# Attention of a two-layer decoder step: jobs by two query heads of both key heads, and sample memory values computed by token

## The diff under test

Window jobs of the prompt go by block n and pair gp of query heads, for both key heads, where they went by block and key head. The key head selects the row half of the array in the scores, and the column half in the values; the matmuls now alternate between halves. The same order is given to the scores and values of the prompt's memory jobs. In sample memory jobs the probabilities become the stationary operand, so that the values come out with tokens on partitions; ScalarE copies them to SBUF, and TensorE transposes them one unit later.

```diff
         for lag, work in ((0, ("scores", j)), (2, ("event", "probs", j, 0)), (3, ("pv", j))):
             after.setdefault(2 * j + lag, []).append(work)
+        if JOBS[j][0] == "smem":
+            after.setdefault(2 * j + 4, []).append(("turn", j))
...
+            def by_token(l, j):
+                act.wait_ge(pvt_mm, 2 * l + JOBS[j][1] + 1)
+                act.activation(otok[:, :], ps[:, 3, 0:256], ACT.Copy).then_inc(pvt_cp, 1)
...
                 elif kind == "pmem":
                     pe.wait_ge(mkT_cp, 2)
-                    for s, h in enumerate(SEGMENT_HEADS):
+                    for s in (0, 2, 1, 3):
+                        h = SEGMENT_HEADS[s]
                         r = slice(64 * (h % 2), 64 * (h % 2) + 64)
                         last = pe.matmul(ps_sc[:, s, :], qmT[r, h // 2, 128 * idx:128 * idx + 128],
                                          mkT[r, l, h // 2, :], start=True, stop=True)
                 elif kind == "pwin":
-                    n, kv = idx
-                    r = slice(64 * kv, 64 * kv + 64)
-                    for g in range(4):
-                        last = pe.matmul(ps_sc[:, g, 0:128 * (n + 1)], qT[r, g, 128 * n:128 * n + 128],
-                                         kvT[r, 0, 0:128 * (n + 1)], start=True, stop=True)
+                    n, gp = idx
+                    for g in range(2):
+                        for kv in range(2):
+                            r = slice(64 * kv, 64 * kv + 64)
+                            last = pe.matmul(ps_sc[:, 2 * kv + g, 0:128 * (n + 1)], qT[r, 2 * gp + g, 128 * n:128 * n + 128],
+                                             kvT[r, 0, 0:128 * (n + 1)], start=True, stop=True)
...
                 if kind == "smem":
                     pe.wait_ge(ld_memv, 16 * (2 * l + idx + 1))
-                    for b in range(4):
-                        for p in range(2):
-                            c = 128 * p + 32 * b
-                            for t in range(2):
-                                last = pe.matmul(ps[:, 3, c:c + 32], mem_v[:, b, t, 128 * p:128 * p + 128],
-                                                 pT[:, t, 32 * b:32 * b + 32], start=t == 0, stop=t == 1)
+                    for t in range(2):
+                        for b in range(4):
+                            last = pe.matmul(ps[32 * b:32 * b + 32, 3, 0:256], pT[:, t, 32 * b:32 * b + 32],
+                                             mem_v[:, b, t, :], start=t == 0, stop=t == 1)
+                    last.then_inc(pvt_mm, 1)
+                    return
                 elif kind == "pmem":
                     pe.wait_ge(mem_cp, 3 + l)
-                    for s, h in enumerate(SEGMENT_HEADS):
-                        out = ps[64 * (h % 2):64 * (h % 2) + 64, 3, 128 * (h // 2):128 * (h // 2) + 128]
+                    for first in (0, 1):
                         for t in range(2):
-                            last = pe.matmul(out, mv[:, l, t, 64 * h:64 * h + 64], pT[:, t, 128 * s:128 * s + 128],
-                                             start=t == 0, stop=t == 1)
+                            for s in (first, first + 2):
+                                h = SEGMENT_HEADS[s]
+                                out = ps[64 * (h % 2):64 * (h % 2) + 64, 3, 128 * (h // 2):128 * (h // 2) + 128]
+                                last = pe.matmul(out, mv[:, l, t, 64 * h:64 * h + 64], pT[:, t, 128 * s:128 * s + 128],
+                                                 start=t == 0, stop=t == 1)
                 elif kind == "pwin":
-                    n, kv = idx
+                    n, gp = idx
                     for t in range(n + 1):
-                        last = pe.matmul(ps[64 * kv:64 * kv + 64, 3, :], kvtok[:, 1, t, 64 * kv:64 * kv + 64],
-                                         pT[:, t, :], start=t == 0, stop=t == n)
+                        for kv in range(2):
+                            last = pe.matmul(ps[64 * kv:64 * kv + 64, 3, 0:256], kvtok[:, 1, t, 64 * kv:64 * kv + 64],
+                                             pT[:, t, 256 * kv:256 * kv + 256], start=t == 0, stop=t == n)
...
+            def turn_values(l, j):
+                pe.wait_ge(pvt_cp, 2 * l + JOBS[j][1] + 1)
+                for p in range(2):
+                    last = pe.transpose(ps[:, 3, 256 + 128 * p:256 + 128 * p + 128], otok[:, 128 * p:128 * p + 128], ident[:, :])
+                last.then_inc(pv_mm, 1)
```

More of the change, by code:

```diff
@@ L187, in beside_units @@
     after[9].append(("event", "conv", 0, 0))
-    order = {"pv": 0, "event": 1, "scores": 2}
+    order = {"pv": 0, "turn": 0, "event": 1, "scores": 2}
     for w in after:
@@ L315, in build_trunk @@
         kstage = take("kstage", [P, 4, 2, 256])
+        otok = take("otok", [P, 256])
         mem_kT_at = place["at"]
@@ L449, in build_trunk @@
         pv_mm = sem("pv_mm")
+        pvt_mm = sem("pvt_mm")
+        pvt_cp = sem("pvt_cp")
         o_hi = sem("o_hi")
@@ L558, in attention_out @@
             if kind == "pwin":
-                n, kv = idx
-                h = slice(64 * kv, 64 * kv + 64)
-                return [(oah, oal, lambda b: b[h, :, 128 * n:128 * n + 128],
-                         ps[h, 3, :].rearrange("p (g t) -> p g t", t=128))]
+                n, gp = idx
+                return [(oah, oal, lambda b: b[:, 2 * gp:2 * gp + 2, 128 * n:128 * n + 128],
+                         ps[:, 3, 0:256].rearrange("p (g t) -> p g t", t=128))]
             parts = []
@@ L567, in attention_out @@
                         h = slice(64 * a, 64 * a + 64)
-                        src = ps[h, 3, 128 * p:128 * p + 128].rearrange("p (b c) -> p b c", c=32)[
+                        src = ps[h, 3, 256 + 128 * p:256 + 128 * p + 128].rearrange("p (b c) -> p b c", c=32)[
                             :, :, (2 * p + a) * 8:(2 * p + a) * 8 + 8]
@@ L1040, in mixer @@
                     for work in SLOTS.get(i, ()):
-                        if work[0] == "pv":
+                        if work[0] == "pv" and JOBS[work[1]][0] == "smem":
+                            by_token(l, work[1])
+                        elif work[0] in ("pv", "turn"):
                             o_copy(l, work[1])
@@ L1274, in scores @@
                     dve.wait_ge(tr_mm, (l if j else l - 1) * N_EVENTS + EVENT_NO[e] + 1)
-                nmax, shift = small[:, 8:8 + n], small[:, 12:12 + n]
                 if l == 0 and JOBS[j] == ("pwin", (0, 0)):
@@ L1281, in scores @@
                     mask = mask_win[:, 256 - w:256].unsqueeze(1).to_broadcast([P, n, w])
-                    nsink = sink_p[:, l, 4 * idx[1]:4 * idx[1] + 4]
+                    nsink = sink_p[:, l, :].rearrange("p (a g) -> p a g", g=4)[:, :, 2 * idx[1]:2 * idx[1] + 2]
                     link(dve.scalar_tensor_tensor(sc[:, 0:n, 0:w], ps_sc[:, 0:n, 0:w], SCALE, mask, ALU.mult, ALU.add))
@@ L1290, in scores @@
                 link(dve.tensor_scalar(small[:, 4:4 + n], small[:, 0:n], -1.0, None, ALU.mult))
[L1291 to L1297, removed]
+                v = lambda c: small[:, c:c + 4].rearrange("p (a b) -> p a b", b=2)
+                link(dve.tensor_tensor(v(8), v(4), nsink, ALU.min))
+                dve.tensor_tensor(v(12), v(8), nsink, ALU.subtract).then_inc(sc_cp, 1)
             def normalise(l, j):
@@ L1447, in mixer @@
                     for work in SLOTS.get(i, ()):
-                        if work[0] == "pv":
+                        if work[0] == "turn" or work[0] == "pv" and JOBS[work[1]][0] != "smem":
                             o_low(l, work[1])
@@ L1981, in mixer @@
                             values(l, work[1])
+                        elif work[0] == "turn":
+                            turn_values(l, work[1])
                         elif work[0] == "event":
```

## The computation

```python
# window attention, 8 query heads on 2 key heads (4 each), blocks of 128 queries,
# keys of the own and the previous block; a learned sink per head
sc = einsum('bnqkgd,bnjkd->bnkgqj', qb, kband) * 64 ** -0.5      # masked to 128 keys back
m  = maximum(max(sc), sink); e = exp(sc - m)
p  = e / (sum(e) + exp(sink - m))
o_a = einsum('bnkgqj,bnjkd->bnqkgd', p, vband)
# memory attention, 4 heads of 64, 256 memory tokens (shared by the prompt, own for each sample sequence)
o_m = softmax(qm @ km.T * 64 ** -0.5) @ vm
merged = sig(gate_a)*(o_a @ p_attn) + sig(gate_c)*(o_c @ p_conv) + sig(gate_m)*(o_m @ p_mem)
x = layer_norm(ALPHA * x + merged @ w_o)
```

## Baseline

| | |
|---|---|
| median of 3 runs | 1629.81 us (1623.01 to 1631.67) |
| the profiled execution | 1625.78 us, its span 1624.0 us |
| TensorE busy | 1560.5 us (96%) |
| TensorE weight loads | 1380.2 us (85%) |
| VectorE busy | 1122.2 us (69%) |
| ScalarE busy | 924.6 us (57%) |
| GpSimd busy | 140.5 us (9%) |
| mean granted TensorE clock | 0.983 of full speed |
| chain that ended last | TensorE 89%, VectorE 4%, DMA 3% |
| DMA | 253 GB/s over the span |

### Its profile

One profiled execution on the slowest core, in us unless ns is written; L12 is line 12 of the kernel. 1 busy time (PEld: TensorE's weight loads), 2 busy tenths in 40 slices (PEclk: granted clock), 3 DMA queues, 4 the chain that ended last, 5 costly groups with the idle time before them and its releaser, 6 DMA issues.

```text
span 1624.0 us, 22705 instructions
## 1 busy us (share of the span) xinstructions
PE 1560.5 (96%) x8999; PEld 1380.2 (85%) x8999; DVE 1122.2 (69%) x1026; ACT 924.6 (57%) x954; POOL 140.5 (9%) x183
## 2 busy tenths in 40 slices
PE   7999999799999799999889999999999999999996
PEld 7999899699999699989768888888888888888785
DVE  5545557544444535565778888888888888888997
ACT  4544444433333454444467777777767777767775
POOL 4103012200002202000500000000000000030000
PEclk9999999899999899999999999999999999999998
DMA  9736449244444245344369999999999999999981
GB/s 301 250 127 197 123 148 393 82 155 156 150 143 150 89 145 161 106 120 141 118 249 366 366 383 364 335 369 366 381 342 366 371 373 376 323 382 388 379 329 59
DMA packets 224826, 410.86 MB, mean 253 GB/s; under 512 B 8401, under 2 KB 110177, under 8 KB 223153
## 3 DMA queue, kind: packets, MB, share of 16 engines
q1 hardware_dynamic: 216848, 380.13, 66.9%
q0 software_dynamic: 7872, 29.26, 5.2%
HBM read 390.84 MB, written 20.48 MB: 253 GB/s over the span
## 4 chain that ended last, share of the span: by engine, by line
PE 89%; DVE 4%; DMA 3%; ACT 2%; POOL 1%; issue 1%; SPq 0%; POOLq 0%; ACTq 0%; DVEq 0%
PE ps L1717 11%; PE ps L1718 11%; PE ps L1719 11%; PE ps L2146 10%; PE ps L2148 10%; PE ps L2147 10%; PE ps L2130 5%; PE ps L2132 5%; PE ps L2131 5%; DMA raw<-in_ffn_w_gate_dram 2%; PE ps L2157 1%; PE ps L1866 1%; DMA raw<-in_w_mem_k_dram 1%; PE ps L1840 1%; PE ps L1903 1%
## 5 line engine op out<-in xcount | busy, mean ns | idle before, releaser
L1194 DVE TENSOR_TENSOR low<-raw,high 128x2048 fp32r<-128x2048 f32 x264 | 603.6, 2291 | 96.4 <-ACT high L870 95.1
L870 ACT ACTIVATE high<-raw 128x2048 fp32r<-128x2048 f32 x264 | 505.9, 1919 | 206.0 <-PE ps L2148 126.4
L1717 PE MATMUL ps<-xh,high 128*128 128x320 f32 x1088 | 345.3, 317 | 19.4 <-DVE xl L1408 17.2
L1204 DVE TENSOR_TENSOR low<-raw,high 128x2048 fp32r<-128x2048 f32 (+1 forms) x91 | 206.7, 2275 | 212.6 <-ACT high L863 212.5
L1718 PE MATMUL ps<-xh,low 128*128 128x320 f32 x1088 | 339.4, 312 | 0.0
L1719 PE MATMUL ps<-xl,high 128*128 128x320 f32 x1088 | 339.1, 312 | 0.0
L2146 PE MATMUL ps<-high,xeh 128*128 128x512 f32 (+1 forms) x768 | 292.0, 380 | 2.7 <-DVE low L1194 1.7
L2148 PE MATMUL ps<-high,xel 128*128 128x512 f32 (+1 forms) x768 | 288.6, 376 | 0.0
L2147 PE MATMUL ps<-low,xeh 128*128 128x512 f32 (+1 forms) x768 | 287.5, 374 | 0.0
L863 ACT ACTIVATE high<-raw 128x2048 fp32r<-128x2048 f32 (+1 forms) x91 | 172.2, 1892 | 166.8 <-PE ps L1719 142.0
L1717 PEld LDWEIGHTS ps<-xh,high 128*128 128x128 f32 x1088 | 207.6, 191 | 32.5 <-issue 22.0
(11 more groups left out here) (354 smaller groups left out, 1688.2 us busy)
## 6 DMA issues: line engine op xcount, KB each, us to landing
raw<-in_exp_w_gate_dram SPq DMA_DIRECT2D x88, 1024.0 KB, 6.3
raw<-in_exp_w_up_dram SPq DMA_DIRECT2D x88, 1024.0 KB, 6.4
raw<-in_exp_w_down_dram SPq DMA_DIRECT2D x88, 1024.0 KB, 6.2
raw<-in_w_in_dram SPq DMA_DIRECT2D x37, 1024.0 KB, 5.4
ybuf<-zeros POOLq DMA_DIRECT2D x12, 1024.0 KB, 17.5
raw<-in_ffn_w_gate_dram SPq DMA_DIRECT2D x11, 1024.0 KB, 5.3
raw<-in_ffn_w_up_dram SPq DMA_DIRECT2D x11, 1024.0 KB, 5.3
raw<-in_w_o_dram SPq DMA_DIRECT2D x8, 1024.0 KB, 5.1
```

The costliest lines, as they stand in the source:

```text
L870: act.activation(high[(N_DENSE + m) % HI_RING][:, :], raw_moe[s][:, :], ACT.Copy).then_inc(hi_done, 1)
L1194: dve.tensor_tensor(low_moe[s][:, :], raw_moe[s][:, :], high[(N_DENSE + m) % HI_RING][:, :].bitcast(F32), ALU.subtract).then_inc(lo_done, 1)
L1204: dve.tensor_tensor(low[n % RING][:, cols], raw[n % RING][:, cols], high[n % HI_RING][:, cols].bitcast(F32), ALU.subtract).then_inc(lo_don ...
L1717: pe.matmul(out, wh, ah, start=first, stop=False)
```

## Measured

The edit saved 1.5% of the run time.

The changed kernel took 1603.15 us (median of 4, 1600.43 to 1605.09) against 1626.98 us before in the same comparison: ratio 0.9851, 95% interval 0.9817 to 0.9886, which is 24.2 us faster, with an interval from 18.5 to 29.8 us. The forecast was 1612 us with a range from 1604 to 1621: the direction held, and the time lies 0.85 us under the range.

What follows compares the result with a forecast made beforehand. The prediction took TensorE to bound the mixers, where the change acts. Its terms, 8.1 + 3.2 + 5.2 + 1.6 = 18.1 us, off 1629.8 us gave 1611.7, forecast as 1612 us, between 1604 and 1621.

Steps and rivals of the forecast that it cites:

- TensorE bounds the mixers, so what the jobs lose comes off the span: Mixers of both layers: TensorE busy all 50 us between 650 and 700 us, so attention job savings shorten the span.
- Sample memory values, 2.0 us a job: Sample memory values: 3.49 us falls to about 1.02 us plus 0.44 us of transposes; 8.1 us over four jobs.
- Window scores, 3.2 us: Window scores, second block: 1.92 us falls to 1.1 us, 0.8 us in four jobs; first block gains nothing.
- Window values, 5.2 us: Window values: second block 1.86 us falls to 1.0 us, first block gains half that; 1.3 us times four.
- Prompt memory values, 1.6 us: Prompt memory values: each job, 1.51 us before, loses 0.4 us, four times.
- Prompt memory scores, nothing: Memory scores of the prompt, 1.14 us before: no gain, since weight loads look like their floor.
- The extra trip to ScalarE should cost TensorE nothing: Sample memory values: the trip to ScalarE and back has a whole weight unit to finish, so no TensorE cost.
- The slower outcome: Mixers: halves not side by side, only 8.1 us gained, turned values late some 5 us at four turns: about 1642 us; slower 0.03.
- the subtraction at the end, 1629.8 less 18.1: Whole kernel: starting time 1629.8 us less the summed job savings of 18.1 us gives 1611.7 us.

Runs made afterwards that it cites:

- the second comparison: The changed kernel once more, no edit, timed beside the kernel before: 1605.16 us (median of 5) against 1625.36 us, ratio 0.9875.

## Looking back

### Why the direction was right and the time fell just under the range

The main cause: TensorE never waits for long in the mixers, the parts of the two layers that hold the attention, and the change takes 21.1 us out of its queue there. The kernel got 24.2 us faster in the first comparison (interval 18.5 to 29.8) and 20.2 us in a second one (17.4 to 23.1). The two mixers together account for 19.5 us of that in the first pair of traces: from the first attention scores to the sample window values the first lasted 179.5 us and then 169.1 us, the second 178.0 and then 169.0 us. In the second pair they account for 18.1 us, since there the changed kernel entered its second mixer at half clock. With the sample memory part of the change alone the mixers got 10.1 us shorter and the kernel 11.4 us faster; with only the grouping by halves, 9.5 us and 9.9 us. They add up to the whole.

- **"TensorE bounds the mixers, so what the jobs lose comes off the span"** held for most of it and not one for one. The job times fell by 10.55 us in the second mixer, and the mixer by 9.02 us. After the last window scores TensorE depends on ScalarE and VectorE, which do the softmax and the merge of the outputs: in the kernel before it resumed 12.56 us after those scores, and in every trace with the new window jobs 12.29 us after them. One window values job lies in that stretch. It lost 0.85 us, the stretch lost 0.27 us, and TensorE's wait for the merge grew from 0.6 to 1.2 us.
- **Sample memory values, 2.0 us a job**: measured 2.49 and 2.42 us less in the matmuls, and 0.22 us more in transposes, so 2.2 us a job. The matmuls came out as the scores of the same job, which have the same shape, had promised (1.00 and 1.07 us for a forecast of 1.02). The transposes were priced at 0.44 us, from a row that shows four transposes; two cost 0.22 us. The term was 8.1 us and measured 8.9.
- **Window scores, 3.2 us**: the second block went from 1.92 to 1.06 us as forecast. The first block had been given nothing, on the argument that weight loads were its floor; it went from 1.08 to 0.65 us, 0.43 us in each of four jobs. The term measured 5.1 us. The argument was wrong: eight instructions that load 128-wide weights on 64 rows took 0.65 us when the job held both halves, 81 ns each, where they took 135 ns on one half. On one half they started one by one, on two in pairs, each pair 0.11 us after the last, so the loads of the two halves ran side by side as well.
- **Window values, 5.2 us**: 1.86 to 1.01 us and 1.00 to 0.58 us, together 5.1 us. **Prompt memory values, 1.6 us**: 1.51 to 1.02 us, 2.0 us. **Prompt memory scores, nothing**: 1.14 us before and after; in both orders each half has four instructions.
- **"The extra trip to ScalarE should cost TensorE nothing"** held nearly: the transposes waited for nothing. But it is they that now signal the end of the job, a whole weight unit later, and the next load into the buffer of the sample memory values waits for that signal. It was issued at 624.1 us and landed 9.1 us later, when TensorE already waited (0.2 us; before it had been issued 16 us ahead of its use). A wait of 0.3 us for ScalarE's copy of the probabilities is new too. With the merge and small gaps this is 1.5 us a mixer, 3.1 us in all, that the sum didn't have.
- **The slower outcome** that was feared, halves that don't run side by side and turned values that come late by some 5 us each, came in neither part.
- **The step that failed** is the subtraction at the end, 1629.8 less 18.1: the sum of the job times was taken as all that changes, the starting time was too high, and the range left only 8 us on the fast side. Between 1611.7 and the measured 1603.15 us lie 8.6 us.
  - None of it is in the sum itself, and that is luck. Its terms were 3.0 us too small (21.1 us measured for 18.1; 1.7 us of that is the first block's scores, put at nothing), and it left out 3.1 us of waits, so 18.0 us remain.
  - 2.8 us are the starting time. 1629.8 was the median of three runs, and the comparison had 1627.0. Larger sets of the kernel before had 1625.7 (17 runs), 1625.4 (9) and 1624.1 (9), so the start was 4 to 6 us high by those.
  - 1.4 us are the clock in the first mixer, for which there was no term.
  - 4.4 us lie outside the mixers: 23.8 us between the medians, less the 19.5 of the mixers. By the same 19.5 the second comparison leaves 0.7 us. The intervals of the two comparisons overlap, so much of this can be scatter between sets of four or five runs; how much stays open.
  - The changed kernel's median in the second comparison, 1605.16 us, is inside the range. The miss of 0.85 us is small against that scatter.
- **The clock in the first mixer.** In both traces of the kernel before, the granted clock fell from 1.00 to 0.89 over 135 to 150 us, beside the second sample memory values job, where 32 instructions with 32 columns each loaded 128-wide weights one after another; the job took 3.84 and 3.88 us for 3.49, and the weight matmuls behind it took 0.27 us each for 0.15. With only the grouping by halves, and the old sample memory values still there, it fell at the first of these jobs instead (0.77 over 115 to 130 us, 3.98 us for the job). In the four traces of kernels with the new sample memory values (the whole change twice, that part alone, and the whole change with the halves one after the other) it never fell inside a mixer; in one of them the second mixer began at a half clock left from the layer norm. The fall went with the old form in three traces of three and with the new form in none of four, which isn't proof that the old form causes it: the second mixer, with the same jobs, never had it.
- **Outside the mixers** the traces differ too, and whether the change has a part in it stays open. In the start, ahead of any changed instruction, the kernel before waited 3.8 and 4.0 us for the prompt memory's activations and then ran at a clock of 0.57 or 0.58 over 25 to 30 us and 0.74 over the next 5 (0.21 us a matmul for 0.12), while the changed kernel waited 2.8 and 2.7 us and kept 1.00; its first scores came 3.6 and 3.5 us earlier. The kernels with parts of the change or another order lay between (waits of 2.8 to 3.2 us, first scores at 50.4 to 51.5 us, for 53.2 before and 49.6 and 49.7 after). Two traces of one kernel agree within 0.2 us here, so it may belong to the kernel; nothing was tried on it. Between the mixers it is otherwise: from the end of the first to the start of the second the changed kernel took 331.9 us in one trace and 334.6 in the other, the kernel before 333.9 and 333.8. This is scatter that the range had to hold.

The Trainium skill ("TensorE: Matmul & The Clock Gate", Part 3 on packing small matmuls) says that matmuls on different row or column groups of the array run at the same time. The trace agrees for both kinds: four groups of 32 columns brought 16 instructions of 256 columns to 1.00 us, starting in fours within 20 ns, and two row halves brought the window scores from 1.92 to 1.06 us. The same page of the Trainium skill says, in its section on LDWEIGHTS, that a load costs by its columns and not by its rows, about columns / 1.2 ns. For the old sample memory values that gives 107 ns, an estimate from the page's figure, and 3.49 us over 32 instructions is 109 ns each: the trace agrees, and with so few columns to move these jobs look bound by their loads. The rows agree too: a 128-wide load was recorded at 187 ns on 64 rows and 192 ns on 128. The figure holds within one half: eight 128-wide loads one after another would be 0.86 us by it, also an estimate, and on two halves the first block's scores took 0.65 us in all.

### What to carry to other kernels

When a matmul moves fewer columns than its weights are wide, price the operands the other way round, even if the result has to be turned afterwards: here 3.49 us became 1.00 us and 0.22 us of transposes. Group small jobs so that each one holds work for both halves of the array; here the order inside mattered only where eight instructions of one half stood in a row. Price the later signal as well as the longer route: whoever waits for the last step of a job (here the load into the same buffer) starts later by as much. And take the starting time from as many runs as can be had: here the median of three was 4.2 us above that of 17.

### What was not expected of the hardware

- The clock can fall while TensorE never pauses. In the kernel before it was busy for all 15 us of 135 to 150, with 14.93 us of weight loads, and the granted clock was 0.89 there, between its levels of 1.2 and 2.4 GHz; what preceded the fall were 32 instructions with 32 columns each behind full weight loads.
- Matmuls on the second half, queued behind four instructions on the first, still ran beside them: the window scores took 1.07 us with one half's four instructions ahead of the other's, and 1.06 us with the halves in turns. Behind eight, in the prompt memory values, they did so only in part, 1.51 us against 1.02 us: the second half joined 0.49 us after the first, with three instructions of the first still to start.
